# Raw token rows into the transposes, and the tokens' factors applied to each projected block

### Which function is being tuned?

```python
D_MODEL, SEQ, N_META, DEPTH = 2048, 256, 16, 1        # L = 272 tokens, 16 of them learned meta tokens

def rmsnorm(x, g):
    xf = x.astype(jnp.float32)
    y = xf * lax.rsqrt(jnp.mean(xf * xf, axis=-1, keepdims=True) + EPS)
    return (y * g.astype(jnp.float32)).astype(x.dtype)

def mixer_layer(h, norm_g, w_in, ...):
    xn = rmsnorm(h, norm_g)
    z = xn @ w_in                                     # 2048 -> 16384 columns
    hy_in, hy_gate, fn_in, fn_gate, qkv, na_gate, merge = jnp.split(z, idx, axis=-1)
    hy_in = short_conv(hy_in, conv_w, conv_b)
    u, x1, x2 = jnp.split(hy_in, HY_ORDER + 1, axis=-1)
    kf = hyena_filters(L, w1, b1, w2, b2, w3, b3, w4, freq, decay)
    y_a = hyena_mixer(u, x1, x2, kf, skip) * jax.nn.silu(hy_gate)
    y_b = fourier_mixer(fn_in) * jax.nn.silu(fn_gate)
    q, k, v = jnp.split(qkv, 3, axis=-1)
    y_c = neighborhood_attention(q, k, v, rpb, meta_bias) * jax.nn.silu(na_gate)
    g_a, g_b, g_c = jnp.split(jax.nn.sigmoid(merge), N_BRANCH, axis=-1)
    m = g_a * (y_a @ w_a) + g_b * (y_b @ w_b) + g_c * (y_c @ w_c)
    return h + m @ w_out
```

### What does the change do?

The token rows are no longer scaled. TensorE transposes them as they were loaded: the first four tiles of 128 columns in two passes, one when the first 128 rows and the meta tokens have landed, one when the last 128 rows have. The identity is loaded ahead of the rows, and the slabs' first four loads no longer wait for the rows. The sums of squares are still taken, one of the three later than before; their square roots and reciprocals are taken once, just ahead of the last four tiles' split, and spread to rows of 128 equal columns, which TensorE transposes into a tile `dev_t` that holds the tokens' factors in every partition. VectorE then multiplies each projected block (`scaled`) by `dev_t` out of PSUM into a buffer `stage`, ahead of its work on the second half slab, and `evac` reads `stage` instead of PSUM; for v the multiplication takes the place of the copy. The merge gates take the factors as the scale of their sigmoid, in two instructions instead of one. The transposes of tiles 12 to 15 move into the middle of the first slab's second half. Three small steps of the filters and spectra move by one place.

```diff
+def blocks_staged(c, name):
+
+    before = 2 + c * (NBLK - 1) + ("u", "q", "k", "x1", "x2", "hgate", "fin", "ngate", "fgate").index(name) + 1 if c >= 0 \
+        else ("fin", "fgate").index(name) + 1
+    return before - 1 if c == LAST and name == "ngate" else before
...
+    dev_rows = place("dev_rows", [128, 3, 128])
+    at[0] = prod_end
+    dev_t = place("dev_t", [128, 1, L])
+    stage = place("stage", [128, 2, L])
...
@@ -435,11 +449,9 @@
         def _(sp):
             sp.dma_start(net[:, :], net_in).then_inc(first_landed, 16)
             sp.dma_start(xin[0:NM, 2, :], meta).then_inc(x_landed[2], 16)
+            sp.dma_start(ident[:, :], ident_in).then_inc(ident_landed, 16)
             sp.dma_start(xin[:, 0, :], x[0:128, :]).then_inc(x_landed[0], 16)
             sp.dma_start(xin[:, 1, :], x[128:256, :]).then_inc(x_landed[1], 16)
-            sp.dma_start(ident[:, :], ident_in).then_inc(ident_landed, 16)
-
-            sp.wait_ge(x_landed[1], 16)
             for w in range(4):
                 sp.dma_start(raw[:, w, :], w_stream[w]).then_inc(w_landed[w], 16)
             for w in range(4, NW):
...
@@ -582,12 +595,21 @@
                 for k in ks:
                     if k >= 4:
                         pe.wait_ge(xt_lo, k - 3)
-                    if k == 8:
-                        pe.wait_ge(x1_scaled, 2)
-                    for t, (p, n) in enumerate(TOK):
-                        last = nc.tensor.transpose(ps[:, 4 + k % 4, p:p + n], xin[0:n, t, 128 * k:128 * k + 128],
-                                                   ident[0:n, 0:n])
-                    last.then_inc(xt_mm, 1)
+                    for t in (0, 2, 1):
+                        turn_part(k, t)
+
+            def turn_part(k, t):
+                p, n = TOK[t]
+                part = nc.tensor.transpose(ps[:, 4 + k % 4, p:p + n], xin[0:n, t, 128 * k:128 * k + 128], ident[0:n, 0:n])
+                if t == 1:
+                    part.then_inc(xt_mm, 1)
+
+            def turn_deviation():
+
+                pe.wait_ge(dev_rowed, 3)
+                for t, (p, n) in enumerate(TOK):
+                    last = nc.tensor.transpose(ps[:, 5, p:p + n], dev_rows[0:n, t, :], ident[0:n, 0:n])
+                last.then_inc(dev_mm, 1)
 
             def make_h4(g, tt):
 
@@ -663,11 +685,14 @@
                     for k in range(8):
                         if nt == 0:
                             pe.wait_ge(xt_lo, k + 1)
+                        elif k == 4:
+                            turn_x(range(12, KT))
                         cols = slice(128 * k, 128 * k + 128)
                         last = three(ps[:, nt, 0:L], w_hi[:, 0, nt, cols], w_lo[:, 0, nt, cols], xn_hi[:, k, :], xn_lo[:, k, :],
                                      k == 0, False)
                     last.then_inc(half_used, 1)
-                    turn_x(range(8 + 4 * nt, 12 + 4 * nt))
+                    if nt == 0:
+                        turn_x(range(8, 12))
 
             def turn(src, bank):
...
@@ -766,17 +791,22 @@
             mlp_matmul(0)
             mlp_matmul(1)
             pe.wait_ge(ident_landed, 16)
-            pe.wait_ge(meta_scaled, 1)
-            pe.wait_ge(x_scaled, 1)
-            pe.wait_ge(x1_scaled, 1)
-            turn_x(range(4))
+            pe.wait_ge(x_landed[2], 16)
+            pe.wait_ge(x_landed[0], 16)
+            for k in range(4):
+                turn_part(k, 0)
+                turn_part(k, 2)
+            pe.wait_ge(x_landed[1], 16)
+            for k in range(4):
+                turn_part(k, 1)
+            turn_x(range(4, 8))
             mlp_matmul(2)
-            turn_x(range(4, 8))
             first_slab()
             pe.wait_ge(xt_lo, KT)
             pe.wait_ge(hid_done, 1)
             make_h4(0, 0)
             make_h4(0, 1)
+            turn_deviation()
             proj_slab(1, 0, 1, 0)
             make_h4(0, 2)
...
@@ -986,15 +1016,15 @@
 
                 n = TOK[t][1]
                 act.wait_ge(x_landed[t], 16)
-                if t < 2:
+                if t != 2:
                     act.wait_ge(x_sq, t + 1)
-                A(ps[0:n, 4:8, :].rearrange("p a n -> p (a n)"), xin[0:n, t, :], ACT.Square,
+                A(kspec[0:n, :, :, :, :].rearrange("p o f r n -> p (o f r n)")[:, 0:D], xin[0:n, t, :], ACT.Square,
                   accum_out=stat[0:n, t:t + 1]).then_inc(x_sq, 1)
 
-            def deviation(t, squares_):
-                n = TOK[t][1]
-                act.wait_ge(x_sq, squares_)
-                A(stat[0:n, 8 + t:9 + t], stat[0:n, t:t + 1], ACT.Sqrt, scale=1.0 / D, bias=stat[0:n, 11:12]).then_inc(x_std, 1)
+            def deviations():
+                act.wait_ge(x_sq, 3)
+                A(stat[0:NM, 10:11], stat[0:NM, 2:3], ACT.Sqrt, scale=1.0 / D, bias=stat[0:NM, 11:12]).then_inc(x_std, 1)
+                A(stat[:, 8:10], stat[:, 0:2], ACT.Sqrt, scale=1.0 / D, bias=stat[:, 11:12]).then_inc(x_std, 1)
 
             def sine(layer):
                 act.wait_ge(mlp_red, layer + 1)
@@ -1010,18 +1040,16 @@
             A(stat[:, 15:16], stat[:, 11:12], ACT.Sin)
             square(2)
             sine(0)
-            deviation(2, 1)
             square(0)
-            deviation(0, 2)
-            square(1)
-            deviation(1, 3)
-            sine(1)
             act.wait_ge(small_landed, 32)
             turned_high(range(2))
+            sine(1)
+            turned_high(range(2, 4))
...
             split(0, 0)
-            turned_high(range(2, 5))
+            turned_high(range(4, 6))
             split(0, 1)
-            turned_high(range(5, 8))
+            turned_high(range(6, 8))
+            square(1)
             def weights4(g):
...
@@ -1066,6 +1094,7 @@
             split(1, 0)
             act.wait_ge(mlp_sin, 3)
             A(hid_s[0:HID, :], hid[:, :], ACT.Copy).then_inc(hid_hi, 1)
+            deviations()
             turned_high(range(12, KT))
             split(1, 1)
             act.wait_ge(zeroed, 1)
...
             def evac(c, name, b):
-                bank = bank_of(c, b)
-                act.wait_ge(half_used, halves_of(c, b))
-                src = ps[:, bank:bank + 2, 0:L]
-                src16 = ps[:, bank:bank + 2, 0:NG]
+                if name != "fin":
+                    act.wait_ge(staged, blocks_staged(c, name))
                 if name in ("u", "x1", "x2"):
                     dst = {"u": u, "x1": x1, "x2": x2}[name]
                     t0 = {"u": 0, "x1": 8, "x2": 16}[name]
                     p0 = L - BLOCKS[b][2]
                     for i in range(2):
-                        ins = A(dst[:, i, p0:L], ps[:, bank + i, 0:L - p0], ACT.Identity,
+                        ins = A(dst[:, i, p0:L], stage[:, i, 0:L - p0], ACT.Identity,
                                 bias=params[:, bass.ds(c * 2 + (CB + t0 + i), 1)],
                                 scale=params[:, bass.ds(c * 2 + (CW + 24 + t0 + i), 1)])
                 elif name == "q":
...
-                                ps[r, bank + hh // 2, 0:NG].rearrange("p (r n) -> p r n", r=4)[:, :, ::-1], ACT.Copy, scale=0.125)
+                                stage[r, hh // 2, 0:NG].rearrange("p (r n) -> p r n", r=4)[:, :, ::-1], ACT.Copy, scale=0.125)
                 elif name == "k":
...
-                    ins = A(gate[:, :, :], src16, ACT.Tanh, scale=0.5)
+                    ins = A(gate[:, :, :], stage[:, :, 0:NG], ACT.Tanh, scale=0.5)
...
@@ -1181,7 +1208,9 @@
                 if m >= 2:
                     act.wait_ge(br_read, m - 1)
                 pair = PAIR["gate", j, b]
-                A(mgate[:, m % 2, :, :], ps[:, pair:pair + 2, :], ACT.Sigmoid).then_inc(gate_done, 1)
+                for tt in range(2):
+                    ins = A(mgate[:, m % 2, tt, :], ps[:, pair + tt, :], ACT.Sigmoid, scale=stat[:, 12 + tt:13 + tt])
+                ins.then_inc(gate_done, 1)
 
...
@@ -1223,6 +1252,7 @@
                         spectra(c, (0, 1), 0)
                     if t == 5:
                         keep_f(2 * c + 1)
+                    if t == 6:
                         spectra(c, (2,), 0)
                     if t in (8, 10, 12, 14):
...
@@ -1351,26 +1382,20 @@
             V.memset(stat[:, 11:12], EPS).then_inc(eps_set, 1)
             dve.wait_ge(first_landed, 16)
             mlp_layer(0)
-            deviation(2, 1)
             mlp_layer(1)
-            V.tensor_scalar(xin[0:NM, 2, :], xin[0:NM, 2, :], stat[0:NM, 14:15], None, ALU.mult).then_inc(meta_scaled, 1)
-            deviation(0, 2)
-            V.tensor_scalar(xin[:, 0, :], xin[:, 0, :], stat[:, 12:13], None, ALU.mult).then_inc(x_scaled, 1)
-            deviation(1, 3)
-            for cols in (slice(0, D // 2), slice(D // 2, D)):
-                V.tensor_scalar(xin[:, 1, cols], xin[:, 1, cols], stat[:, 13:14], None, ALU.mult).then_inc(x1_scaled, 1)
             dve.wait_ge(small_landed, 32)
-            turned_low(range(2))
+            turned_low(range(4))
             split(0, 0)
-            turned_low(range(2, 5))
```

(79 more changed lines are left out.)

### What did one profiled run look like?

How to read it: one execution, slowest core, us unless ns; L and a number is a source line. 1 busy time by engine, 2 the same in 40 slices (tenths; PEclk the granted TensorE clock), 3 DMA queues, 4 the chain that set the end, 5 groups by cost and what they waited for, 6 DMA issues and landing times.

```text
span 1146.2 us, 17303 instructions
## 1 busy us (share of the span) xinstructions
PE 1119.3 (98%) x7222; PEld 1014.1 (88%) x7222; DVE 762.2 (66%) x1141; ACT 561.2 (49%) x771; POOL 59.9 (5%) x98
## 2 busy tenths in 40 slices
PE   4999999999999999999999999999999999999997
PEld 2899999999999999999999988888888888888886
DVE  6668788678788588886878765554555455455554
ACT  6655545555555455464464464444444444444443
POOL 4020000300000300002000000000000000000000
PEclk9999999999999999999999999999999999999999
DMA  8635434553345533345433475555555555556652
GB/s 313 229 126 177 148 119 149 186 182 120 138 148 172 172 144 137 124 154 176 175 135 142 140 280 186 184 184 187 196 199 188 186 184 184 187 196 244 254 184 110
DMA packets 30494, 201.56 MB, mean 176 GB/s; under 512 B 3872, under 2 KB 4192, under 8 KB 7744
## 3 DMA queue, kind: packets, MB, share of 16 engines
q1 hardware_dynamic: 25024, 180.16, 44.7%
q0 software_dynamic: 5248, 19.77, 5.2%
q10 hardware_dynamic: 144, 0.52, 0.1%
HBM read 195.19 MB, written 5.24 MB: 175 GB/s over the span
## 4 chain that ended last, share of the span: by engine, by line
PE 86%; DVE 8%; ACT 3%; issue 3%; DMA 0%; ACTq 0%; DVEq 0%
PE ps L564 27%; PE ps L566 27%; PE ps L565 27%; DVE w_lo L1297 2%; ACT w_hi L979 1%; PE ps L569 1%; PE ps L588 1%; DVE k_lo L1297 1%; PE ps L718 1%; DVE hm L1384 1%; DVE prod L1531 1%; PE ps L678 1%; DVE prod L1532 0%; DVE q_two L1494 0%; DVE u L1482 0%
## 5 line engine op out<-in xcount | busy, mean ns | idle before, releaser
L1297 DVE TENSOR_TENSOR w_lo<-raw,w_hi 128x1024 fp32r<-128x1024 f32 x336 | 408.2, 1226 | 284.1 <-ACT w_hi L979 283.4
L979 ACT ACTIVATE w_hi<-raw 128x1024 fp32r<-128x1024 f32 x336 | 351.6, 1057 | 378.4 <-PE ps L566 377.4
L564 PE MATMUL ps<-xn_hi,w_hi 128*128 128x272 f32 (+2 forms) x1280 | 368.4, 288 | 2.4 <-DVE w_lo L1297 2.4
L566 PE MATMUL ps<-xn_hi,w_lo 128*128 128x272 f32 (+2 forms) x1280 | 366.0, 286 | 0.0
L565 PE MATMUL ps<-xn_lo,w_hi 128*128 128x272 f32 (+2 forms) x1280 | 365.9, 286 | 0.0
L564 PEld LDWEIGHTS ps<-xn_hi,w_hi 128*128 128x128 f32 x1280 | 242.7, 190 | 5.1 <-issue 3.0
L565 PEld LDWEIGHTS ps<-xn_lo,w_hi 128*128 128x128 f32 x1280 | 242.6, 190 | 0.8
L566 PEld LDWEIGHTS ps<-xn_hi,w_lo 128*128 128x128 f32 x1280 | 242.7, 190 | 0.0
L564 PE MATMUL ps<-w_hi,xn_hi 128*128 128x512 f32 x384 | 152.3, 397 | 0.0
L566 PE MATMUL ps<-w_hi,xn_lo 128*128 128x512 f32 x384 | 150.9, 393 | 0.0
L565 PE MATMUL ps<-w_lo,xn_hi 128*128 128x512 f32 x384 | 150.6, 392 | 0.0
(11 more groups left out here) (245 smaller groups left out, 1350.8 us busy)
## 6 DMA issues: line engine op xcount, KB each, us to landing
raw<-w_stream SPq DMA_DIRECT2D x168, 1024.0 KB, 4.9
branch_y<-ystage POOLq DMA_DIRECT2D x12, 256.0 KB, 3.4
y_raw<-branch_y POOLq DMA_DIRECT2D x3, 1024.0 KB, 6.4
xin<-x SPq DMA_DIRECT2D x2, 1024.0 KB, 6.6
w4s<-w POOLq DMA_DIRECT2D x16, 128.0 KB, 5.3
absd<-decay POOLq DMA_DIRECT2D x8, 256.0 KB, 7.2
h<-x POOLq DMA_DIRECT2D x2, 1024.0 KB, 8.9
rows_t<-rpb POOLq DMA_DIRECT2D x8, 219.0 KB, 6.3
```

The costliest lines, as they stand in the source:

```text
L564: mm(out_ap, a_hi, b_hi, start=first, stop=False)
L566: return mm(out_ap, a_lo, b_hi, start=False, stop=last)
L979: A(w_hi[:, w % 2, part, :], raw[:, w % 4, 1024 * part:1024 * part + 1024], ACT.Copy).then_inc(hi_done, 1)
L1297: return V.tensor_tensor(dst, src, hi.bitcast(F32), ALU.subtract)
```

### How fast was the old version?

| what | before |
| --- | --- |
| median of 3 runs | 1148.08 us (1147.64 to 1148.43) |
| the profiled execution's own time | 1148.06 us |
| its span in the profile | 1146.2 us |
| TensorE matmul, busy | 1119.3 us (98%) |
| VectorE, busy | 762.2 us (66%) |
| ScalarE, busy | 561.2 us (49%) |
| mean granted TensorE clock | 0.996 |
| chain that ended last | 86% PE, 8% DVE, 3% ACT, 3% issue |

### What was predicted before the run?

The prediction took TensorE to bound the kernel nearly everywhere. A start 7 us earlier, less 0.5 to 1.5 us given back, with the products in the chunks costing TensorE nothing, made about 6 us: 1142.0 us, between 1139.5 and 1145.8.

### Did it help?

New time over old: 1.0052, so slower.

The change made the kernel slower: 1154.19 us (1153.71 to 1154.37, 5 runs) against 1148.17 us before (1147.64 to 1148.43), a ratio of 1.0052 with a 95% interval of 1.0039 to 1.0064.

A forecast was written before the change was run, and what follows sets the result against it.

The forecast's parts named there:

- TensorE bounds the kernel nearly everywhere, so the gain must come from the start: Start, before the first projection: unscaled rows let transposes start near 9 us, first projection at about 17.7 us, 7 us earlier.
- The 0.5 to 1.5 us that were to be given back before the second slab: Before the second slab: square roots, reciprocals, row copies and third sum of squares 1 us, extra transposes under 0.5 us.
- the sum: Whole kernel: 7 us gained at the start less 0.5 to 1.5 us given back, about 6 us faster.
- The products mostly fall into VectorE's wait for ScalarE's half slab, so TensorE should not feel them: Chunks: nine VectorE multiplications of some 0.7 us each mostly fit a 20.3 us wait over 42 halves; no TensorE cost.
- The strongest way to the other side: Start and crowded slabs: late last rows and VectorE's added 25 us cost over 6 us, about 1151 us; slower given 0.05.
- The first half: Start: slab loads, no longer held back, delay the last rows; no size given of its own.
- The second half: Crowded slabs: VectorE's added 25 us in all make TensorE wait; no cost given of its own.

### Why was the prediction wrong?

The main cause first: a hand-off between VectorE and ScalarE that the change put into the evacuation of every projected block but v and that the prediction had not counted. What ScalarE had read from PSUM as soon as TensorE was done, it now reads only when VectorE, the busier engine, has made its product with the tokens' factors, and VectorE then waits for ScalarE's result in turn. ScalarE sat idle 39.2 us for these products, and VectorE, which had never waited at these places before, up to 1.9 us behind ScalarE's rounding of k in each chunk and up to 1.1 us behind the exponentials of three heads. That uses up the slack in front of TensorE at the softmax, the second forward transform and the unfolding, and TensorE waited 12.0 us there, where it had not waited before; the 2.4 us that it had waited for half slabs are gone. Two reorderings that leave all the work in place showed it: with the exponentials of three heads ahead of ScalarE's evacuation the kernel took 1146.54 us, and with k's product ahead of two filter instructions 1148.53 us, against 1154.19 us for the change. The hand-off is the largest part and not the whole: with the products kept and nobody waiting for them the kernel took 3.7 us more than with neither, with products of two columns that ScalarE waits for 7.8 us more, and with both 18.0 us more.

Point by point:

- "TensorE bounds the kernel nearly everywhere, so the gain must come from the start": right in the main, and the start gave it. The first projection began 6.2 us earlier where I had said 7, for the transposes began at 9.75 us, behind the small network's second layer, and the work from there to the first projection took 8.8 us and not 7.7, 0.6 us of it a wait for the first split tiles. The 0.5 to 1.5 us that were to be given back before the second slab don't show: TensorE's wait for the last split tiles is 1.0 us, and was 1.1. So the kernel entered the chunks 6.6 us ahead, where the sum had 5.5 to 6.5; the six other kernels with the same start entered them 6.8 to 8.5 us ahead. With no product and no hand-off in the chunks the kernel took 1136.84 us, 12.0 us less than before; 8.2 us of that were there when the first slab of the first chunk was done, and 3.2 us came in the chunks.
- "The products mostly fall into VectorE's wait for ScalarE's half slab, so TensorE should not feel them": this is the step that failed. I took a mean of idle time, 20.3 us over 42 halves, for slack at each place, and I counted the product's duration only; what now had to wait for it I put at nothing. For the duration alone it came nearer: with products of the same size that nobody waits for, the kernel took 1140.58 us, 3.7 us above the kernel with none and still 8.3 us below the kernel before. With products of two columns that ScalarE still waits for, it took 1144.63 us, 7.8 us above the one with none. With both it is 18.0 us, 6.5 us more than the sum of the two, 4.9 us of it in the chunks. There it stands mostly at two places, by the slabs' releases in each of the last three chunks: at the first softmax TensorE lost nothing to the products alone, 1.4 us to the round trip alone and 1.9 us to both; at the second forward transform nothing, 0.4 us and 1.0 us. That is what delays do that first use up slack; how much of it is ScalarE's slower reading out of SBUF, which only the change has, was not measured by itself.
- The strongest way to the other side was given as slab loads that delay the last rows, and VectorE's added time in the crowded slabs, with 1151 us. The first half cost nothing: the last rows did land 1.25 us later, but the first pass of the transposes still ran from 9.75 us without a break, since its first eight need only the first 128 rows and the meta tokens. The second half named the right engine, but the added time by itself is the smaller part, 3.7 of 18.0 us, and the result lies 3 us beyond its 1151.
- The three small moved steps were left out of the sum. One of them was worth as much as the hand-off costs by itself: with the third part of the first spectra put back to its old place, and products and hand-off as in the change, the kernel took 1162.82 us, 8.0 us more by the differences from the kernel before. The kernel before waited 0.8 us for a half slab at that place in three chunks; with neither products nor hand-off these waits are gone, which fits the same move. The other two moved steps were not tried by themselves.

The Trainium skill, "PSUM — Partial Sum Buffer", section "Engine vs sequencer instructions", says that the queues of ScalarE and VectorE are strictly first in, first out. The traces agree: the exponentials, whose input was ready, came only after the evacuation that waited 2.17 us for its product, until they were put ahead of it in the program.

Still open is how the 15.9 us that products and hand-off together cost in the chunks divide between the single blocks; only k's product was moved by itself. The two reorderings were not tried together.

### What carries over to other kernels?

When a step is put in front of a hand-over between two engines, count not only its duration but the round trip: which engine now waits for which, what stands ahead of the new step in that queue, and what stands behind the waiting instruction in the other. Busy shares and mean idle times don't show it; read, at each place where the bounding engine takes a result, how much earlier than needed it came before. And if a new wait can't be avoided, first put work that is ready ahead of it: here, with three exponentials moved, that gave back 7.3 us, more than the 3.7 us that the products themselves cost.

### What was unexpected of the hardware?

The start varies between kernels whose start is the same code, in two ways. The first is a load. TensorE's first matmuls wait for the small network's weights, which landed 3.92 us after the start in the trace of the change and 3.22 us in that of the kernel that keeps the products and has nobody wait for them:

```profile
3.22 1.16 PE L588 MATMUL ps<-net 33*64 33x272 f32 x2 [3.22 <-DMA net<-net_in]
```

From there to the first projection it is 14.67 us in the one (18.59 us) and 14.68 us in the other (17.90 us), and as much in the five other kernels with this start. So after the change the start hangs on this load and the small network behind it, and no longer on the token rows.

The second is TensorE's rate. Its first matmuls of 272 columns go at one per 0.226 us, 1.2 columns a ns, which is the 1.2 GHz level, and later at one per 0.127 us, 2.1 columns a ns, which only the 2.4 GHz level can give; the granted clock in the profile is 1.00 in both stretches (20 to 24 us and 26 to 28 us). These rows of the timeline after show the three products of one step, 0.68 us a step and then 0.38:

```profile
22.15 0.43 PE L577 MATMUL ps<-xn_hi,w_hi 128*128 128x272 f32 x1
...
22.83 0.43 PE L577 MATMUL ps<-xn_hi,w_hi 128*128 128x272 f32 x1
...
26.57 0.29 PE L577 MATMUL ps<-xn_hi,w_hi 128*128 128x272 f32 x1
...
26.95 0.29 PE L577 MATMUL ps<-xn_hi,w_hi 128*128 128x272 f32 x1
```

The slow rate lasted until 23.7 us in this trace, 23 matmuls, and until 20.8 us in the other, 12 matmuls; TensorE had been busy without a break since 13.97 and 13.28 us. A slow matmul costs 0.1 us more, so eleven more of them are 1.1 us. With the 0.7 us of the load that makes the 1.8 us by which the two stand apart when slab 3 is released (6.5 and 8.3 us ahead of the kernel before; 6.6 and 8.2 at the first slab of the first chunk). Neither part comes from the hand-off. The Trainium skill, "TensorE: Matmul & The Clock Gate", section "Part 1: The HAM clock gate (the "warmup" mystery)", gives 1.2 GHz as the level of an idle array and says that the number of matmuls at it varies from run to run. The trace agrees with the level by the 0.226 us; the number varied here between kernels with the same start, of one profiled execution each.
